# Half of the output projection's products moved into the RWKV recurrence of a hybrid block

### What does this kernel compute?

```python
def reference(x, ..., w_out, norm2_gain, w_router_group, w_router_expert, w_exp_gate, w_exp_up, w_exp_down):
    h = rms_norm(x, norm1_gain[l])
    proj = h @ w_in[l]
    ...
    sb_out = stick_breaking_attention(q, k, v)...       # channels 0..511
    rw_out = rwkv7_time_mix(proj[..., SB_COLS:], ...)   # channels 512..1023
    mix = jnp.concatenate([sb_out, rw_out], axis=-1)
    x = x + mix @ w_out[l]                              # 2048 x 1024 @ 1024 x 1024, float32
    h2 = rms_norm(x, norm2_gain[l])
    x = x + hierarchical_moe(h2, ...)
```

### Which lines change?

Four of the eight k-tiles of the output projection, those of attention, are multiplied during the recurrence for token tiles 2 to 15, one tile a step in steps 0 to 13. A step makes eight products (two column halves of four k-tiles), one behind each of eight groups of its own work, into bank 7. VectorE adds each finished half to the rows of `x`, and the sums are stored to the output rows in memory. R loses its second bank, so what stood in its two halves is now made one after another: the low-rank product is split in two, and the order of the waits around it changes. The stage behind makes only k-tiles 4 to 7 for these tiles and loads the stored sums in place of `x`. Tiles 0 and 1 are made whole at the end of the recurrence, as before, from rows placed in a buffer of `rkv`.

```diff
-        X, Y, Z, R = [ps[:, 2 * x:2 * x + 2, :] for x in range(4)]
+        X, Y, Z = [ps[:, 2 * x:2 * x + 2, :] for x in range(3)]
+        R, half_ps = ps[:, 6, :], ps[:, 7, :]
...
+                    if 1 <= n <= N_EARLY:
+                        store_half(n - 1, 1)
+                        if n + 1 < N_EARLY:
+                            mix.load_early(sp, early(n + 1))
+                        if n < N_EARLY:
+                            load_half(n, 0)
...
+                def add_half(n, half):
+                    dve.wait_ge(mix.part_loaded[half], n * 16 + 16)
+                    dve.wait_ge(mix.half_done, 2 * n + half + 1)
+                    dve.tensor_tensor(mix.part[:, half, :], mix.part[:, half, :], half_ps, ALU.add).then_inc(mix.half_added, 1)
...
+                def early_product():
...
+                    half, k = made // mix.EARLY, made % mix.EARLY
...
+                    if k == 0:
+                        pe.wait_ge(mix.half_added, 2 * turn + half)
+                    done = pe.matmul(half_ps, mix.rows[:, early(turn) % 2, k, :], mix.w[:, k, half * 512:(half + 1) * 512], start=(k == 0), stop=(k == mix.EARLY - 1))
...
-                def lora_products(m):
+                def lora_decay(m, n, t):
                     pe.wait_ge(tanh_ready, m + 1)
+                    if there(t):
+                        pe.wait_ge(out_ready, t + 1)
...
+                def lora_rate(m):
+                    pe.wait_ge(sig_ready, m + 1)
+                    lora_product(m, 1).then_inc(lora_done, 1)
...
                 def key_norm(m):
                     pe.wait_ge(sq_ready, m + 1)
-                    pe.wait_ge(sig_ready, m + 1)
+                    pe.wait_ge(a_ready, m + 1)
...
                 def variance(t, m):
                     pe.wait_ge(dev_ready, t + 1)
                     if there(m):
-                        pe.wait_ge(a_ready, m + 1)
+                        pe.wait_ge(ss_ready, m + 1)
...
+                def gate(t, n):
+                    pe.wait_ge(gate_ready, t + 1)
+                    if there(n):
+                        pe.wait_ge(bonus_ready, n + 1)
...
                     if there(n):
                         scores1(n)
+                        early_product()
...
                         scores2(n)
+                        early_product()
...
                         bonus_sum(n, t, m)
+                        early_product()
...
                         level_T(n, 0)
+                        early_product()
...
                         level_T(n, 1)
+                        early_product()
...
                         level_T(n, 2)
+                        early_product()
                     if there(m + 1):
-                        lora_products(m + 1)
+                        lora_decay(m + 1, n, t)
...
                         level_T(n, 3)
+                        early_product()
+                    if there(m + 1):
+                        lora_rate(m + 1)
...
                         level_T(n, 4)
+                        early_product()
...
+    EARLY = KT // 2
+    WHOLE = 2
...
     def load_rows(self, sp, t, s):
-        sp.dma_start(self.rows[:, s, :, :], self.dram[:, :, bass.ds(t * P, P)]).then_inc(self.loaded[s], 16)
+        sp.dma_start(self.rows[:, s, :, :], self.dram[:, self.EARLY:KT, bass.ds(t * P, P)]).then_inc(self.rows_loaded[s], 16)
...
+    def rest_products(self, pe, s, half):
+        for k in range(self.EARLY, KT):
...
                 def load(t, s):
-                    sp.dma_start(x_t[:, s, :], x[0, bass.ds(t * P, P), :]).then_inc(x_loaded[s], 16)
+                    rows = x[0, bass.ds(t * P, P), :] if isinstance(t, int) and t < mix.WHOLE else x1_dram[bass.ds(t * P, P), :]
+                    sp.dma_start(x_t[:, s, :], rows).then_inc(x_loaded[s], 16)
```

More of the change, by code:

```diff
@@ L975, in vec, with early, whole_rows @@
             return vecs[:, v, pair(m, st):pair(m, st) + 1]
+        N_EARLY = NT - mix.WHOLE
+        def early(n):
+            return mix.WHOLE + n
+        def whole_rows(t):
+            slot = (STEPS - 3 + t) % 3
+            return rkv[:, slot, :, :, :].rearrange("p a s t -> p (a s t)")[:, 0:KT * P].rearrange("p (k t) -> p k t", t=P)
         def wide(mask):
@@ L985, in load_lora @@
                 def load_lora(m):
-                    sp.wait_ge(lora_done, m - 1)
+                    sp.wait_ge(lora_done, 2 * (m - 1))
                     rec.fetch_lora(sp, m)
@@ L1007, in load_gate, with store_half, load_half @@
                     sp.dma_start(gd[:, m % 2, :], rec.pT[LORA + LW + LA:LORA + LW + LA + LG, rec.tokens(m)]).then_inc(gate_loaded[m % 2], 16)
+                def store_half(n, half):
+                    sp.wait_ge(mix.half_added, 2 * n + half + 1)
+                    mix.store_part(sp, early(n), half)
+                def load_half(n, half):
+                    if n >= 1:
+                        sp.wait_ge(mix.part_stored[half], n * 16)
+                    mix.load_x(sp, early(n), half)
                 load_gate(0)
                 load_gate(1)
+                for n in range(2):
+                    mix.load_early(sp, early(n))
+                load_half(0, 0)
                 for n in range(-1, STEPS + 2):
+                    if 1 <= n <= N_EARLY:
[4 more added lines that the diff above has]
+                            load_half(n, 0)
                     if there(n + 3):
@@ L1020, in _ @@
                         load_gate(n)
-                    if n == NG + 4:
+                    if 0 <= n < N_EARLY:
+                        load_half(n, 1)
+                        store_half(n, 0)
+                    if n in (STEPS - 2, STEPS - 1):
+                        t = n - (STEPS - 2)
+                        sp.wait_ge(bonus_ready, n)
                         sp.wait_ge(stored[0], (NG // 2 + 1) * 16)
-                        for t in range(2):
-                            mix.load_rows(sp, t, t)
+                        mix.load_whole(sp, t, whole_rows(t))
+                for half in range(2):
+                    sp.wait_ge(mix.part_stored[half], N_EARLY * 16)
                 for s in range(2):
                     sp.wait_ge(stored[s], STEPS // 2 * 16)
+                    mix.load_rows(sp, 2 + s, s)
             @block.gpsimd
@@ L1088, in decay @@
                 def decay(m):
-                    act.wait_ge(lora_done, m + 1)
+                    act.wait_ge(lora_done, 2 * m + 1)
                     if m >= 1:
@@ L1092, in decay @@
                     for st in range(2):
-                        done = act.activation(sig[:, st, :], R[:, 0, st * GT:(st + 1) * GT], ACT.Sigmoid, bias=vec(W0, m, st))
+                        done = act.activation(sig[:, st, :], R[:, st * GT:(st + 1) * GT], ACT.Sigmoid, bias=vec(W0, m, st))
                     done.then_inc(sig_ready, 1)
@@ L1098, in rate @@
                         act.wait_ge(kk_ready, m)
-                    act.wait_ge(lora_done, m + 1)
+                    act.wait_ge(lora_done, 2 * m + 2)
                     for st in range(2):
-                        done = act.activation(a_g[:, st, :], R[:, 1, st * GT:(st + 1) * GT], ACT.Sigmoid, bias=vec(A0, m, st))
+                        done = act.activation(a_g[:, st, :], R[:, st * GT:(st + 1) * GT], ACT.Sigmoid, bias=vec(A0, m, st))
                     done.then_inc(a_ready, 1)
@@ L1184, in log_variance @@
                     act.wait_ge(var_done, t + 1)
-                    act.activation(both(rstd), R[:, 1, :], ACT.Ln, bias=zero_eps[:, 1:2], scale=1.0 / HD).then_inc(lnvar_ready, 1)
+                    act.activation(both(rstd), R[:, :], ACT.Ln, bias=zero_eps[:, 1:2], scale=1.0 / HD).then_inc(lnvar_ready, 1)
                 act.wait_ge(consts, 1)
@@ L1230, in _ @@
                     if there(m + 1):
+                        decay(m + 1)
                         key_squares(m + 1)
@@ L1298, in gated @@
                         dve.wait_ge(stored[t % 2], t // 2 * 16)
-                    dve.tensor_tensor(outp[:, t % 2, :, :].rearrange("p s t -> p (s t)"), both(yn), R[:, 0, :], ALU.mult).then_inc(out_ready, 1)
+                    dve.tensor_tensor(outp[:, t % 2, :, :].rearrange("p s t -> p (s t)"), both(yn), R[:, :], ALU.mult).then_inc(out_ready, 1)
                 def weigh_bonus(n):
                     dve.wait_ge(bonus_done, n + 1)
-                    dve.tensor_tensor(bonus[:, n % 3, :, :].rearrange("p s t -> p (s t)"), R[:, 1, :],
+                    dve.tensor_tensor(bonus[:, n % 3, :, :].rearrange("p s t -> p (s t)"), R[:, :],
                                       rkv[:, n % 3, 2, :, :].rearrange("p s t -> p (s t)"), ALU.mult).then_inc(bonus_ready, 1)
@@ L1363, in _ @@
                         grow_X1(n, 0)
+                    if 0 <= n < N_EARLY:
+                        add_half(n, 0)
                     if there(b):
@@ L1385, in _ @@
                         largest_root(m + 1)
+                    if 0 <= n < N_EARLY:
+                        add_half(n, 1)
             @block.tensor
@@ L1389, in _ @@
```

(124 more changed lines are left out.)

7 lines of the change are left out of this document (1 added, 6 removed).

### What did one profiled run look like?

The page is one execution under the profiler, slowest core; times in us unless marked ns, Lnnn a source line. Parts: engine busy times, 40 slices in busy tenths (PEclk is TensorE's granted clock), DMA queues, the critical chain, the costliest instruction groups (busy, mean ns, idle before and its releaser), DMA issues. The chain is left out here.

```text
span 2711.1 us, 87599 instructions
## 1 busy us (share of the span) xinstructions
PE 2541.3 (94%) x37008; PEld 1572.4 (58%) x37009; DVE 1174.1 (43%) x2439; ACT 1058.0 (39%) x2119; POOL 773.3 (29%) x916
## 2 busy tenths in 40 slices
PE   7999999999999999688888888999799999999998
PEld 3444444444467777477777754555455566555564
DVE  2333321111299999466666632334422222222222
ACT  1111110000177778566666533444133333333333
POOL 0000030000000000466666611112344444444443
PEclk9999999999999999899999999999799999999999
DMA  4111131111122203011111106553399988889993
GB/s 145 59 58 58 58 113 62 48 68 46 56 79 76 76 10 110 26 45 48 41 48 46 44 12 193 186 186 117 116 314 326 324 297 290 304 296 373 303 320 84
DMA packets 227325, 370.01 MB, mean 136 GB/s; under 512 B 35009, under 2 KB 116417, under 8 KB 224418
## 3 DMA queue, kind: packets, MB, share of 16 engines
q1 hardware_dynamic: 213186, 328.72, 35.1%
q0 software_dynamic: 13920, 38.03, 5.9%
HBM read 296.17 MB, written 70.52 MB: 135 GB/s over the span
## 5 line engine op out<-in xcount | busy, mean ns | idle before, releaser
L2341 PE MATMUL gu_ps<-gate_up_,xT 128*32 128x256 f32 x6336 | 362.0, 379 | 9.0 <-issue 6.9
L347 PE MATMUL ps<-low,high 128*128 128x512 f32 x768 | 337.7, 596 | 2.4 <-issue 2.4
L2412 DVE STREAM_TRANSPOSE xT<-xg 128x256 f32<-128x256 f32 x145 | 95.2, 656 | 483.6 <-PE gu_ps L2341 480.0
L2341 PEld LDWEIGHTS gu_ps<-gate_up_,xT 128*32 128x32 f32 x6336 | 205.5, 110 | 151.6 <-DVE h L2426 29.7
L2390 ACT COPY y<-y_ps 32x256 f32<-32x256 f32 x576 | 210.1, 365 | 193.6 <-PE y_ps L2350 179.3
L2350 PE MATMUL y_ps<-down_,hT 128*32 128x256 f32 x4608 | 276.8, 379 | 1.7 <-ACT y L2390 1.7
L347 PEld LDWEIGHTS ps<-low,high 128*128 128x128 f32 x768 | 144.6, 192 | 173.5 <-issue 173.5
L722 DVE TENSOR_TENSOR_SCAN h_all<-h_all 128x512 f32<-128x512 f32 x192 | 243.0, 1325 | 3.3 <-ACT h_all L680 2.9
L1782 PE MATMUL ps<-high 128*128 128x512 f32 x512 | 232.1, 604 | 8.8 <-DMA high<-mixT 8.8
L2309 POOL DMA_INDIRECT out<-y,put x144 | 194.6, 1351 | 158.8 <-ACT y L2390 92.1
L2301 POOL DMA_INDIRECT xg<-h,take x146 | 144.8, 992 | 293.9 <-DVE h L2426 235.8
(11 more groups left out here) (325 smaller groups left out, 4331.3 us busy)
## 6 DMA issues: line engine op xcount, KB each, us to landing
down_<-in_w_exp_down SPq DMA_DIRECT2D x128, 512.0 KB
gate_up_<-in_w_exp_gate SPq DMA_DIRECT2D x88, 512.0 KB
gate_up_<-in_w_exp_up SPq DMA_DIRECT2D x88, 512.0 KB
high<-in_w_exp_gate SPq DMA_DIRECT2D x40, 512.0 KB
high<-in_w_exp_up SPq DMA_DIRECT2D x40, 512.0 KB
pT<-low SPq DMA_DIRECT2D x13, 1024.0 KB, 3.9
rkv<-pT SPq DMA_DIRECT2D x96, 128.0 KB, 2.6
high<-in_x SPq DMA_DIRECT2D x16, 512.0 KB, 3.9
```

The lines of the kernel that those rows point to most:

```text
L347: done = pe.matmul(qkv_ps[:, part, :], hT[:, s, k, :], w_sb[:, k, part * SBW:(part + 1) * SBW], start=(k == 0), stop=(k == KT - 1))
L2341: last = pe.matmul(gu_ps[QUARTERS[q], 0:2 * P].rearrange("t (x f) -> t x f", x=2), xT[:, k * ROWS:(k + 1) * ROWS], w_gu[s][:, k, :, q * P: ...
L2412: dve.transpose(xT[:, :].rearrange("p (k t) -> p k t", k=KT), xg[j][:, :].rearrange("t (p k) -> t k p", k=KT))
```

### How fast was the old version?

| | us |
|---|---|
| time, median of 3 (2703.35 to 2707.84) | 2705.53 |
| the profiled execution's own time | 2712.85 |
| its span | 2711.1 |
| recurrence, about | 1105 to 1600 |
| one step of it (ScalarE's `Ln` of line 1185, 1240.43 to 1271.52) | 31.1 |
| first and last product of the output projection | 1594.2 to 1880.7 |
| experts, about | 1950 to 2711 |

### What was expected?

The prediction took TensorE to bound the stage after the recurrence, then the loop through VectorE and ScalarE. Its terms, -80 us given back and +52 paid in the recurrence, made -28 us: 2678 us, range 2646 to 2714.

### What happened to the run time?

The edit cost 1.1% of the run time.

The kernel takes 2734.66 us (median of 4, 2730.86 to 2737.68) against 2706.69 us before (median of 4); the ratio is 1.011, with a 95% interval of 1.0097 to 1.0123. The change makes the kernel slower by 28 us.

The account below looks back on a forecast made before the run.

Parts of the forecast that it names:

- TensorE sets the time of the loop over token tiles: Stage after the recurrence: TensorE sets 16.84 us a tile; with eight products fewer, the VectorE and ScalarE loop binds at 11.0 us.
- 14 tiles give back 80 us: Output projection after the recurrence: a tile falls from 16.84 to about 11.1 us, so 14 tiles return about 80 us.
- The products bring 98 us of matmul: Recurrence: eight products add 7.0 us a step, 98 us in all; about half falls into waits, leaving 49 us.
- The waits on the one bank R and two adds a step cost some 3 us: Recurrence: the longer order of waits on bank R and two VectorE adds of about 0.65 us add some 3 us.
- The rival: Recurrence: issue gaps are instruction supply and stay; products cost 98 us against 80 given back, about 2724 us; chance of slower 0.16.

### Why was the prediction wrong?

The prediction was 2678 us, 28 us faster, in a range of 2646 to 2714; the kernel takes 2734.66 us and is 28 us slower. The main cause of the slowdown is that the recurrence pays 80 us for taking the work in, while the loop over token tiles behind it gives back only 54. Of the 80 us, 56 are the products themselves: with them alone left out, the last step's variance is read 24 us later than before the change instead of 80. TensorE had only 4.3 us of idle time in a step of 30.0 us (the prediction took one long step, 31.1 us, for the step); with eight products that hold it for 8.4 us, 0.75 is left, and the step is 35.3 us. Two terms of the prediction failed: the give-back of the loop (54 us, not 80) and the price of the room that was made for the products (24 us, not 3).

- **TensorE sets the time of the loop over token tiles, and without half the products a loop through VectorE and ScalarE of 11.0 us would take over.** Right. Where nothing else waits, the adds are 11.2 us apart, against 16.84 us a tile before.
- **14 tiles give back 80 us.** Wrong in size: 54.1 us came back, 26 fewer. This step took the operands for present. Every second tile took 15.9 us, because SyncE issued the rows of `mixT` (the output projection's operands) behind four loads of expert weights and TensorE waited 26.1 us for them; behind such a wait the products also ran slower (four took 6.53 us in place of 3.60). With the rows issued first, the loop gave back 76.7 us (22.5 more: 14.1 by less idle time of TensorE, 8.4 by the same matmuls at a granted clock of 0.94 in place of 0.88), and the kernel ran at 1.0025 of the time before (1.0016 to 1.0035) in place of 1.011. The order had been the same before the change, but at 16.84 us a tile it left TensorE busy for 50 of 50 us.
- **The products bring 98 us of matmul, 0.88 us each, and about half hides, so they cost 49 us.** The half was right and the 98 was not. A product alone among 64x64 matmuls holds TensorE for 1.06 us, and some 0.9 only in a run of four, so the eight of a step hold it for 8.4 us and 112 bring 117. They cost 56 us, which leaves 52% hidden. In 12 steps they added 92.1 us of busy time, and 47.8 of them went into idle time, of which hardly any is left to fill.
- **The waits on the one bank R and two adds a step cost some 3 us.** Wrong in size, and the step that was furthest off in proportion: without products the recurrence was still 23.9 us longer than before. The adds were 6.1 us of it; 17.8 us stayed with R in one bank, its order of waits, and the added transfers together. The prediction priced this without any row. Each of the functions that share R (decay, rate, norm, variance, gate, bonus) now waits for the one ahead of it to be read; with products and adds left out TensorE waited 7.8 us for ScalarE's sigmoid in 12 steps, where the kernel before does not wait for it. Which part of the 17.8 us is the bank and which the transfers stays open. So does what they cost while the products are in: the split of the 80 us follows the order in which parts were left out, and no run kept the products and gave R its second bank back.
- **The rival: the issue gaps are instruction supply and stay, and the products cost their full 98 us.** Wrong as a mechanism: the gaps fell from 33.8 to 3.7 us in 270, and came back (35.4 us) when the products were left out. Its time of 2724 us lay nearer by luck, since other terms grew.

The sum as measured, in the spans of the profiled executions: +56 for the products, +6 for the adds, +18 for the bank, its order and the transfers, +4 between the recurrence and the first tile, -54 in the loop, -5 behind it: +25 us, 2711.1 to 2735.9. The -5 lies in the experts, which the change leaves alone; the profiled execution of the kernel before was 6 us above its median, so it is not shown to be an effect, and without it the sum is 30 us, near the 28 of the medians.

### What carries over to other kernels?

Work moved into the waits of a nearly full engine is hidden at most as far as that engine is idle, here 4.3 us a step, and the later part is dearer: the first half of the columns cost 1.1 us a step and the second 2.6. Price what must be given up to make room (a bank, a buffer, an order of waits) as its own term, and leave the moved work out in a first experiment to see that term alone. When a stage loses its limit, look at the transfers next: one that was in time at 16.84 us a tile was late at 11, and moving its issue ahead of the bulk loads was worth 22.5 us, by shorter waits and by the faster clock that came with them.

### What did the runs show of the hardware?

A 128x128 float32 product of 512 columns that stands alone between 64x64 matmuls holds TensorE for 1.06 us from start to next start, 0.97 where 96x128 matmuls follow, and one in a run of four for 0.88 to 0.91. At 256 columns a lone product still holds it for 0.63 us. Waits of about 4 us in the loop over token tiles went with slower products behind them: 6.53 us for four in place of 3.60, at a granted clock of 0.83 in the stretch. Idle time before a matmul that the profile puts down to "issue" can be filled by other work: 33.8 us before, 3.7 with the products, 35.4 without them again, in 270 us each.
